# Zero rows written from SBUF during the projection, and the head merge moved one head earlier on GpSimd

## The chip, the cores and the metric

One core of a Trainium2 chip runs one program. The metric is the device time in microseconds (us). TensorE (PE in the profile), VectorE (DVE), ScalarE (ACT), GpSimd (POOL) and the queue engine SyncE (SP) each work through their own instruction list, and meet only at semaphores. Transfers are issued from SP, ACT and POOL and run on 16 shared DMA engines.

## The reference, cut to what matters

1024 tokens of width 1024 pass through two blocks. The change touches only the attention of the first one, and the memory that its mixture of experts scatters into:

```python
hn = rms_norm(h, norm_mix_g[layer])
proj = hn @ w_in[layer]                       # 24 column tiles of 128
y_dil = dilated_mixture_attention(...)        # 8 heads, dilations 1, 4, 16
y_na = neighbourhood_attention(...)           # 8 heads, 8 x 16 windows
h = h + concatenate([rms_norm(y_dil), rms_norm(y_na)]) @ w_out[layer]
h = h + hierarchical_moe(...)                 # top group, then top 2 of 4 experts
...
# dilated_mixture_attention: one softmax per pattern, merged by their log-sum-exps
weights = jax.nn.softmax(lses, axis=0)
return jnp.sum(weights[..., None] * outs, axis=0)
```

## The kernel before, in words

The whole program is written by hand as five instruction lists. The part around the change has three stages.

**Projection (about 15 to 320 us of the profile).** `parts_tile` computes one of 24 column tiles of the projection with 48 matmuls: each fp32 operand is split into two fp32r parts, and three products are summed. POOL splits the weights of each tile (`split`), and twelve tiles of a later weight too (`split_in2`). Tiles 0 to 15 are queries and keys (`U_QKV`), 16 to 23 values; after each value tile (`U_VT`) DVE scales it and TensorE transposes it (`U_V`). Four PSUM banks are used in turn; a bank is free when its `emptied` semaphore says so. ACT copies each result out (L1569). The norm's inverse roots come late: DVE makes a diagonal of them (`norm_inverse`, L1917), TensorE spreads it over all partitions (`norm_root`, L1065) after tile m == 10, and ACT copies the result to `RB` at its own step m == 10. Meanwhile DVE makes eight tables of rotations for the second block (`TURNS`, L2100 to L2109), and ACT sends table m - 6 to memory (L1575) after copying tile m; the copy of tile m + 1 therefore waits for table m - 6.

**Attention (about 320 to 585 us).** 16 heads of four units each, `u` = 0 to 63; heads 0 to 7 are dilated, 8 to 15 neighbourhood heads. At step t TensorE does `scores(t)` (L1100), `turn(t - 2)` (L1131) and `mix(t - 3)` (L1160). DVE adds the strip of biases and takes the maximum (`biased`, L2150) and copies results out (`head_out`); ACT takes the exponentials. For head h, POOL first converts keys and queries into fp32r parts (L831 to L835; keys into `KH`, `KL`), once the scores of head h - 2 are done since its buffers are those of that head. The parts stand on 64 partitions, and SP doubles them onto the other 64 (`double`, two copies `work_part<-work_part`, L668); `scores` of head h wait for both copies. POOL then issues the copy of head h's strip.

A dilated head has a near and a far result. The near part's rows go to memory and come back in another order: `store_rows` (`head_rows<-hT`, L673) waits for the second unit of the head, `load_rows` (`hT<-head_rows`, L680) waits until that store has landed. DVE computes the merging weights (`merge_diffs` at step 4h + 10, `merge_weights` at step 4h + 12, its last instruction L2185) with an exponential of ACT between them (step 4h + 11). POOL's `merge(h)` (three operations, L806 to L808) waits for them (`weights_ready`). On POOL `merge(h - 4)` stands behind the conversion of head h. `T_SQ` to `T_PART` are the steps at which ACT, DVE and TensorE begin to square, scale, turn and split the merged dilated heads; the first waits for all eight merges.

**Zeros.** The experts read token slots `x_slots` (31 blocks of 128 rows of 4 KB), which must be zero where no token is scattered. ACT issues one copy of 512 KB from an input array `zeros` at every second step t, 31 in all (L1638).

Of the kernel before, what the change touches and what calls it, by code (L numbers as in the profile page):

```python
# [7 lines left out]
P = 128  # L8
S = 1024
D = 1024  # L10
NT = D // P
# [13 lines left out]
NBLK = 2 * S // P + N_EXP - 1  # L25
# [62 lines left out]

def build(nc, xT, params, w_in, w_out, w_moe, w_in2, w_out2, w_up, w_down, dil_strip, na_strip, s5_b, s5_c, zeros, out):
    f32, i32, u32 = mybir.dt.float32, mybir.dt.int32, mybir.dt.uint32  # L90
# [10 lines left out]
    with ctx:  # L101
# [187 lines left out]
        def take(k):  # L289
            at[0] += k  # L290
            return at[0] - k
# [57 lines left out]
        mix_use = take(1)  # L349
        U_QKV += [take(1) for m in range(2, 11)]  # L350
        n_mix = add_late_norm(Hp, "norm_mix", [Wp[22], Wp[23], Wp[11]], mix_use, take(1), (BHI, [hTr[t][:, :] for t in range(NT)]))
        U_QKV += [take(1) for m in range(11, 16)]
        U_VT, U_V = [], []
# [6 lines left out]
        T_DIFF, T_EXP, T_WEIGHT = 10, 11, 12  # L360
        T_SQ, T_ROOT, T_SCALE, T_TURN, T_PART = 46, 50, 51, 53, 62
        use_s, use_t, use_o, use_f = {}, {}, {}, {}
# [191 lines left out]
        block = ctx.enter_context(nc.Block())  # L554

# [72 lines left out]
        def _(sp):  # L630
# [32 lines left out]
            def double(h):  # L663

                own, other = halves_of(h)
                for part, done_part in ((KH, 1), (KL, 3)):
                    sp.wait_ge(qk_parts, 4 * h + done_part)
                    sp.dma_start(part[h % 2][other, :].bitcast(f32), part[h % 2][own, :].bitcast(f32)).then_inc(dup_loaded[h % 2], 16)  # L668

            def store_rows(h):  # L670

                sp.wait_ge(heads_done, 4 * h + 2)
                sp.dma_start(head_rows[h % 2].rearrange("(u p r) e -> p r u e", u=2, r=NR), OB[h % 2].rearrange("p (r u) e -> p r u e", u=2)).then_inc(rows_stored, 16)  # L673

            def load_rows(h):

                sp.wait_ge(rows_stored, 16 * (h + 1))
                if h >= 2:
                    sp.wait_ge(merged, h - 1)
                sp.dma_start(OBN[h % 2], head_rows[h % 2].rearrange("(t p) e -> p t e", p=P)).then_inc(rows_loaded[h % 2], 16)  # L680
# [17 lines left out]
            for u, src in enumerate(units):  # L698
# [8 lines left out]
                if u == U_OUT:  # L707
                    sp.wait_ge(qkv_ready, 20)
                    sp.dma_start(v_rows.rearrange("(t p) e -> p t e", p=P), W[:, 16:24, 0:HALF]).then_inc(v_stored, 16)
                    double(0)  # L710
                    load_near_values()
                    double(1)
                    for h in range(2, NH):
                        if h < 10:
                            store_rows(h - 2)
                        double(h)
                        if h < 10:
                            load_rows(h - 2)
                if u == U_OUT + 2:
# [43 lines left out]
        def _(pool):  # L763
# [35 lines left out]
            def merge(h):  # L799

                far, rows = OBN[h % 2][:, :, 0:DH], bT[:, :, h * DH:(h + 1) * DH]
                w = [stats(h, 2 + n).unsqueeze(2).to_broadcast([P, NT, DH]) for n in range(2)]
                pool.wait_ge(qk_parts, 4 * (h + 5))
                pool.wait_ge(weights_ready, h + 1)
# [10 lines left out]
            for h in range(NH):  # L815
# [24 lines left out]
                pool.dma_start(STRIPS[h % 2], dil_strip[h] if h < 8 else na_strip[h - 8]).then_inc(strip_loaded[h % 2], 16)  # L840
                if 4 <= h < 12:
                    merge(h - 4)
            pool.wait_ge(mm_done, done(use_s[NU - 1]))
# [88 lines left out]
        def _(pe):  # L932
# [143 lines left out]
            for m in range(2, 16):  # L1076
                parts_tile(U_IN + m, U_QKV[m], *n_mix["parts"])
                if m == 10:
                    norm_root(n_mix)
# [422 lines left out]
        def _(act):  # L1502
# [48 lines left out]
            for m in range(24):  # L1551
                if m == 16:
                    for i in range(4):
                        act.wait_ge(turns_stored[i], 32)
                if m in (12, 14):
                    act.wait_ge(parked, 32 * (EARLY - 1 + (m - 12) // 2))
# [12 lines left out]
                act.activation(dst, src, ACT.Copy, scale=DH ** -0.5 if m < 8 else 1.0).then_inc(qkv_ready, 1)  # L1569
                if m == 10:  # L1570
                    act.wait_ge(root_spread, n_mix["spread"] + 1)
                    act.activation(RB, PS[bank(n_mix["root_use"])][:, :], ACT.Copy).then_inc(roots_copied, 1)
                if 6 <= m < 14:
                    act.wait_ge(turns_ready, m - 5)
                    act.dma_start(s5_turns[m - 6], TURNS[(m - 6) % 4]).then_inc(turns_stored[(m - 6) % 4], 16)  # L1575
# [54 lines left out]
            for t in range(NU + LAG_O):  # L1630
# [4 lines left out]
                if t % 4 == T_EXP % 4 and 0 <= t - T_EXP < DIL_UNITS:  # L1635
                    merge_exps((t - T_EXP) // 4)
                if t % 2 == 1 and t // 2 < NBLK:
                    act.dma_start(x_slots[t // 2 * P:(t // 2 + 1) * P, :], zeros).then_inc(slots_zeroed, 16)  # L1638
                if T_SQ <= t < T_ROOT:
# [162 lines left out]
            for c in range(2):  # L1802
                n = P_GLU + c
# [949 lines left out]
def pack(i):  # L2753
# [72 lines left out]
    for g in range(16):  # L2826
# [9 lines left out]
        "s5_b": bm.reshape(P, 2, 8 * P), "s5_c": cm.reshape(P, 512),  # L2836
        "zeros": np.zeros((P, D), f),
    }
# [14 lines left out]
```

## Time and profile before

| what | value |
|---|---|
| median of 3 runs | 2358.37 us (2353.43 to 2359.11) |
| profiled execution, its own time | 2359.11 us |
| profiled execution, span | 2357.3 us |
| TensorE busy | 2163.1 us, 92% |
| DVE / POOL / ACT busy | 1167.9 / 959.4 / 524.1 us |
| moved by DMA | 286.94 MB, mean 122 GB/s |
| granted clock, mean | 0.961 |

The span runs from the first to the last instruction; the time of the execution is 1.8 us longer. A TensorE share of 92% says that most stages are bound by it; what a change of other engines is worth is read from the gaps in TensorE's list and from what ended them. All times are from one profiled execution, and clock times are counted from the start of its span.

### The profile page before, as it was taken

The page shows a single profiled execution, that of the slowest core. Times are in us where ns is not written, and L with a number is a line of the kernel's source. Part 1 is how long each engine was busy: PE and PEld are TensorE (multiplying, and loading weights), DVE is VectorE, ACT ScalarE, POOL GpSimd, SP SyncE. Part 2 cuts the span into 40 slices and gives each one's busy share as a digit, 9 for nine tenths or more (in the row PEclk, how much of TensorE's full clock was granted, in tenths as well). Part 3 has the DMA queues.
Part 4 walks back from the last instruction along what each step waited for, and adds up shares of the span by engine and source line. Part 5 has one row for each costly group of instructions (what it writes and reads, how often), then busy time and mean ns, then how long its engine had stood idle before and what let it go on. Part 6 is the DMA issues. An engine that isn't in the chain of part 4 may idle for free.

```text
span 2357.3 us, 26335 instructions
## 1 busy us (share of the span) xinstructions
PE 2163.1 (92%) x10096; PEld 1698.4 (72%) x10096; DVE 1167.9 (50%) x1927; ACT 524.1 (22%) x903; POOL 959.4 (41%) x591
## 2 busy tenths in 40 slices
PE   7979989987993999996898998899999999999997
PEld 5857779987762666664574566588888888888875
DVE  7999554545222222225688975844431342243135
ACT  3000137766321111111320023321110110011011
POOL 5643255663446657103017740343323332332324
PEclk9989989988996999998999998999999999999998
DMA  6543146655437879326422210311111111111113
GB/s 251 192 165 125 64 114 159 156 154 163 166 153 289 303 268 354 128 83 221 174 72 107 105 38 18 126 45 45 54 34 56 54 38 52 54 50 41 54 31 112
DMA packets 78961, 286.94 MB, mean 122 GB/s; under 512 B 24136, under 2 KB 24264, under 8 KB 71176
## 3 DMA queue, kind: packets, MB, share of 16 engines
q1 hardware_dynamic: 60216, 189.50, 23.8%
q10 hardware_dynamic: 11072, 57.15, 6.8%
q0 software_dynamic: 7552, 38.60, 4.5%
q8 instruction: 84, 1.38, 0.2%
q14 instruction: 37, 0.30, 0.0%
HBM read 212.28 MB, written 80.81 MB: 124 GB/s over the span
## 4 chain that ended last, share of the span: by engine, by line
PE 70%; DVE 17%; issue 4%; POOL 4%; DMA 3%; ACT 3%; SPq 0%; ACTq 0%; DVEq 0%; POOLq 0%
PE ps L1002 13%; PE ps L1004 13%; PE ps L1006 13%; PE ps L1256 4%; PE ps L1160 3%; PE ps L1100 3%; PE ps L1240 2%; PE ps L1236 2%; PE ps L1131 2%; PE ps L1238 2%; PE ps L1237 2%; DVE small L1971 2%; DVE work L2107 2%; DVE work L2105 1%; DVE work L2109 1%
## 5 line engine op out<-in xcount | busy, mean ns | idle before, releaser
L1002 PE MATMUL ps<-work_part 128*128 128x512 f32 x1760 | 549.5, 394 | 18.2 <-ACT work L1569 15.6
L1006 PE MATMUL ps<-work_part 128*128 128x512 f32 x1760 | 543.3, 390 | 0.0
L777 POOL CAST work_part<-ring 128x1024 fp32r<-128x1024 f32 (+2 forms) x124 | 119.6, 964 | 763.1 <-PE ps L1006 633.5
L1002 PEld LDWEIGHTS ps<-work_part 128*128 128x128 f32 x1760 | 330.5, 189 | 93.6 <-ACT work L1569 17.3
L1006 PEld LDWEIGHTS ps<-work_part 128*128 128x128 f32 x1760 | 331.3, 188 | 69.2
L1004 PE MATMUL ps<-work_part 128*128 128x512 f32 x1152 | 354.7, 389 | 0.0
L781 POOL TENSOR_TENSOR work_part<-ring,work_part 128x1024 fp32r<-128x1024 f32 (+2 forms) x124 | 282.4, 2277 | 15.9 <-PE ps L1454 6.1
L1004 PEld LDWEIGHTS ps<-work_part 128*128 128x128 f32 x1152 | 216.3, 188 | 44.8
L1004 PE MATMUL ps<-hT_part,work_part 128*128 128x512 f32 x608 | 188.9, 392 | 0.0
L2228 DVE TENSOR_TENSOR hT<-ps,hT 128x1024 f32<-128x1024 f32 x40 | 49.0, 1224 | 261.5 <-PE ps L1006 245.0
L1004 PEld LDWEIGHTS ps<-hT_part,work_part 128*128 128x128 f32 x608 | 115.3, 190 | 24.6
L863 POOL TENSOR_TENSOR experts_lo<-pages,experts_hi 128x1024 fp32r<-128x1024 f32 x48 | 113.4, 2363 | 12.6 <-DMA pages<-w_moe 9.3
L1160 PE MATMUL ps<-work,hT 128*128 128x64 f32 x864 | 109.8, 281 | 5.9 <-ACT hT L1596 5.9
L1872 ACT ACTIVATE work<-ps,cst 128x1024 f32<-128x1024 f32 x22 | 26.6, 1208 | 398.6 <-DVE ps L2650 398.6
L1256 PE MATMUL ps<-pages,work 128*128 x248 | 111.6, 593 | 1.6 <-DVE work L2360 1.6
L1160 PEld LDWEIGHTS ps<-work,hT 128*128 128x128 f32 x864 | 107.7, 202 | 7.4 <-ACT hT L1596 5.3
L1100 PE MATMUL ps<-work_part 128*128 128x256 f32 (+2 forms) x416 | 88.6, 355 | 18.5 <-DMA work_part<-work_part 7.8
L2650 DVE TENSOR_TENSOR ps<-ps,cst 128x1024 f32<-128x1024 f32 x22 | 27.1, 1232 | 144.0 <-PE ps L1006 137.4
L984 PE MATMUL ps<-work_part 128*128 128x512 f32 x160 | 66.9, 418 | 32.6 <-DVE hT_part L1951 16.9
L2150 DVE CUSTOM_DVE_ANT_0 hT<-ps,hT 128x256 f32<-128x256 f32 (+1 forms) x130 | 52.4, 454 | 86.1 <-PE ps L1100 69.8
L1256 PEld LDWEIGHTS ps<-pages,work 128*128 128x128 f32 x248 | 47.0, 190 | 60.7 <-issue 60.7
L1100 PEld LDWEIGHTS ps<-work_part 128*128 128x128 f32 x416 | 74.2, 242 | 20.4 <-issue 16.4
(390 smaller groups left out, 3434.7 us busy)
## 6 DMA issues: line engine op xcount, KB each, us to landing
pages<-w_moe SPq DMA_DIRECT2D x16, 2048.0 KB, 9.3
ring<-w_up_units SPq DMA_DIRECT2D x44, 512.0 KB, 3.4
w_parts<-work_part SPq DMA_DIRECT2D x36, 512.0 KB, 3.6
work_part<-w_parts SPq DMA_DIRECT2D x36, 512.0 KB, 4.0
pages<-w_moe SPq DMA_DIRECT2D x16, 1024.0 KB, 7.0
x_slots<-zeros ACTq DMA_DIRECT2D x31, 512.0 KB, 4.6
work<-x_slots ACTq DMA_DIRECT2D x31, 512.0 KB, 6.0
y_slots<-work ACTq DMA_DIRECT2D x31, 512.0 KB, 2.7
```

The lines of the kernel that those rows point to most:

```text
L777: pool.tensor_copy(WHI[n % 2][:, 0:cols], w).then_inc(whi_ready, 1)
L781: pool.tensor_tensor(WLO[n % 2][:, 0:cols], w, WHI_F[n % 2][:, 0:cols], ALU.subtract).then_inc(wlo_ready, 1)
L863: lo = pool.tensor_tensor(XLOW[:, at_lo:at_lo + S], w, hi.bitcast(f32), ALU.subtract)
L984: mm = pe.matmul(pss[i][:, c], ws[i][0][:, w], hi[k][:, c], start=(k == 0), stop=(lo is None and k == last))
L1002: pe.matmul(ps[:, c], whi[:, w], hi[k][:, c], start=(k == 0), stop=False)
L1004: pe.matmul(ps[:, c], whi[:, w], lo[k][:, c], start=False, stop=False)
L1006: mm = pe.matmul(ps[:, c], wlo[:, w], hi[k][:, c], start=False, stop=(k == len(hi) - 1))
L1100: mm = pe.matmul(o, lhs, of_part(part), start=(part is keys[0]), stop=(part is keys[1]))
L1160: mm = pe.matmul(ps[:, s_ * DH:(s_ + 1) * DH], PT[u % 2][:, c:c + P], v, start=(n == 0), stop=(n == len(values) - 1))
L1256: mm = pe.matmul(ps[:, half * HALF:(half + 1) * HALF], HAT[b % 2][:, f * P:(f + 1) * P], xw[:, bass.ds(pages[b] + 4 * S + f * S + half * H ...
L2150: dve.tensor_tensor_reduce(out=SB[u % 3][:, at[s_]:at[s_ + 1]], in0=PS[bank(n)][:, c:c + w], in1=st[:, b:b + w], scale=-1.0, scalar=3.0e38 ...
L2228: dve.tensor_tensor(Hp[m], PS[bank(n0 + m)][:, :], Hp[m], ALU.add).then_inc(h_ready, 1)
```

## The change

Four things are changed together.

The 31 blocks of zeros are written from a 128 x 128 tile of zeros in SBUF, read eight times over for each row, by ACT after its copies of value tiles 16 to 22 (five blocks each, then one). The tile `ZERO` is a corner of the array that the last value copy (m == 23) overwrites, so ACT waits there for all 31. The input array is gone.

The norm's root is spread and copied after tile m == 6.

SP waits for all four conversions of a head before it issues the two copies that double it, and for heads 2 to 9 it does the store, the wait for its landing and the load of head h - 2 ahead of them.

POOL merges head h - 3 behind the conversion of head h, and `T_SQ` to `T_PART` come two steps earlier.

```diff
-        U_QKV += [take(1) for m in range(2, 11)]
+        U_QKV += [take(1) for m in range(2, 7)]
         n_mix = add_late_norm(Hp, "norm_mix", [Wp[22], Wp[23], Wp[11]], mix_use, take(1), ...)
-        U_QKV += [take(1) for m in range(11, 16)]
+        U_QKV += [take(1) for m in range(7, 16)]
...
-        T_SQ, T_ROOT, T_SCALE, T_TURN, T_PART = 46, 50, 51, 53, 62
+        T_SQ, T_ROOT, T_SCALE, T_TURN, T_PART = 44, 48, 49, 51, 60
...
+        ZERO = Wp[23][:, S - P:S]
...
             def double(h):
                 own, other = halves_of(h)
-                for part, done_part in ((KH, 1), (KL, 3)):
-                    sp.wait_ge(qk_parts, 4 * h + done_part)
+                sp.wait_ge(qk_parts, 4 * (h + 1))
+                for part in (KH, KL):
                     sp.dma_start(part[h % 2][other, :].bitcast(f32), part[h % 2][own, :].bitcast(f32)).then_inc(dup_loaded[h % 2], 16)
-            def store_rows(h):
+            def turn_rows(h):
                 sp.wait_ge(heads_done, 4 * h + 2)
                 sp.dma_start(head_rows[h % 2]..., OB[h % 2]...).then_inc(rows_stored, 16)
-            def load_rows(h):
                 sp.wait_ge(rows_stored, 16 * (h + 1))
                 if h >= 2:
                     sp.wait_ge(merged, h - 1)
...
                     for h in range(2, NH):
                         if h < 10:
-                            store_rows(h - 2)
+                            turn_rows(h - 2)
                         double(h)
-                        if h < 10:
-                            load_rows(h - 2)
...
-                pool.wait_ge(qk_parts, 4 * (h + 5))
                 pool.wait_ge(weights_ready, h + 1)
...
-                if 4 <= h < 12:
-                    merge(h - 4)
+                if 3 <= h < 11:
+                    merge(h - 3)
...
                 parts_tile(U_IN + m, U_QKV[m], *n_mix["parts"])
-                if m == 10:
+                if m == 6:
                     norm_root(n_mix)
...
                 if m == 16:
                     for i in range(4):
                         act.wait_ge(turns_stored[i], 32)
+                    link(act.activation(ZERO, ident, ACT.Copy, scale=0.0))
+                if m == 23:
+                    act.wait_ge(slots_zeroed, 16 * NBLK)
...
-                if m == 10:
+                if m == 6:
                     act.wait_ge(root_spread, n_mix["spread"] + 1)
...
+                for b in range(max(m - 16, 0) * 5, min(max(m - 15, 0) * 5, NBLK)):
+                    act.dma_start(x_slots[b * P:(b + 1) * P, :].rearrange("p (k n) -> p k n", n=P),
+                                  ZERO.unsqueeze(1).to_broadcast([P, NT, P])).then_inc(slots_zeroed, 16)
...
-                if t % 2 == 1 and t // 2 < NBLK:
-                    act.dma_start(x_slots[t // 2 * P:(t // 2 + 1) * P, :], zeros).then_inc(slots_zeroed, 16)
```

POOL's list around head 4 before. `work_part25` to `28`, `39` and `40` are the parts of keys and queries of even and odd heads; L831 to L835 are a conversion, L840 the strip's copy, L806 to L808 a merge:

```order
L831 CAST work_part28<-work 64x1024
L832 CAST work_part27<-work 64x1024
L834 TENSOR_TENSOR work_part40<-work,work_part28 64x1024
L835 TENSOR_TENSOR work_part27<-work,work_part27 64x1024
L840 DMA hT<-dil_strip 128x896
L831 CAST work_part26<-work 64x1024
L832 CAST work_part25<-work 64x1024
L834 TENSOR_TENSOR work_part39<-work,work_part26 64x1024
L835 TENSOR_TENSOR work_part25<-work,work_part25 64x1024
L840 DMA hT<-dil_strip 128x896
L806 TENSOR_TENSOR hT<-hT 128x8x64
L807 TENSOR_TENSOR work<-work,hT 128x8x64
```

The same place in the changed kernel, where the line numbers are five less:

```order
L826 CAST work_part28<-work 64x1024
L827 CAST work_part27<-work 64x1024
L829 TENSOR_TENSOR work_part40<-work,work_part28 64x1024
L830 TENSOR_TENSOR work_part27<-work,work_part27 64x1024
L835 DMA hT<-dil_strip 128x896
L801 TENSOR_TENSOR hT<-hT 128x8x64
L802 TENSOR_TENSOR work<-work,hT 128x8x64
L803 TENSOR_TENSOR work<-work,hT 128x8x64
L826 CAST work_part26<-work 64x1024
L827 CAST work_part25<-work 64x1024
L829 TENSOR_TENSOR work_part39<-work,work_part26 64x1024
L830 TENSOR_TENSOR work_part25<-work,work_part25 64x1024
```

The merge of head 0 stands ahead of the conversion of head 4 now, and was behind it.

SP's list from head 1 to head 2 before; L668 is the doubling, L673 the store of head 0's rows and L680 their load:

```order
L668 DMA work_part28<-work_part28 64x1024
L668 DMA work_part40<-work_part40 64x1024
L673 DMA head_rows<-hT 512x2x66
L668 DMA work_part26<-work_part26 64x1024
L668 DMA work_part39<-work_part39 64x1024
L680 DMA hT<-head_rows 128x8x66
```

And now (L669, L674, L678 for the same three):

```order
L669 DMA work_part28<-work_part28 64x1024
L669 DMA work_part40<-work_part40 64x1024
L674 DMA head_rows<-hT 512x2x66
L678 DMA hT<-head_rows 128x8x66
L669 DMA work_part26<-work_part26 64x1024
L669 DMA work_part39<-work_part39 64x1024
```

The load, with its wait for the store, has moved ahead of the two copies that double head 2.

## Rows read from the trace of the kernel before

**Rows 1.** Busy time by stretch: us, then PE, PEld, DVE, ACT, POOL, clock, DMA share, GB/s.

```profile
160.00:170.00 10.00, 9.28 (x35) 7.57 (x36) 9.36 (x37) 0.67 (x1) 0.00 (x0) 0.81 0.25 105
```

**Rows 2.** Timeline, projection: start us, us, engine, instruction, idle before and releaser.

```profile
98.40 1.03 ACT L1569 ACTIVATE work<-ps 128x1024 f32<-128x1024 f32 x1 [9.85 <-PE ps L1006]
...
119.85 1.23 DVE L1917 TENSOR_TENSOR work<-std,cst 128x1024 f32<-128x1024 f32 x1
...
144.62 1.96 PE L1065 MATMUL ps<-work,cst 128*128 128x512 f32 x4 [2.74 <-ACT work L1569]
160.72 1.22 PE L1002 MATMUL ps<-work_part 128*128 128x512 f32 x2 [14.14 <-ACT work L1569]
...
244.69 1.10 PE L1087 MATMUL ps<-cst,work 128*128 128x128 f32 x8 [4.01 <-DVE work L2122]
...
318.24 1.03 ACT L1569 ACTIVATE work<-ps 128x1024 f32<-128x1024 f32 x1 [10.78 <-PE ps L1087]
```

**Rows 3.** DMA: zeros from 320 to 600 us, their landings, `head_rows` from 374.5 to 376.7.

```profile
q10 hardware_dynamic: 992, 16.25, 19.7%
...
DMA to landing us min/median/max: 3.5/4.6/10.4
...
q1 hardware_dynamic: 1042, 0.27, 61.5%
```

**Rows 4.** Timeline of PE: first scores of heads 0 and 1.

```profile
322.82 5.73 PE L1100 MATMUL ps<-work_part 128*128 128x256 f32 x26 [1.11 <-ACT work L1569]
...
341.45 2.24 PE L1100 MATMUL ps<-work_part 128*128 128x256 f32 x8 [4.63 <-DMA work_part<-work_part]
```

**Rows 5.** Timeline of PE: first scores of heads 3, 8, 9, 10 and 11.

```profile
375.61 2.12 PE L1100 MATMUL ps<-work_part 128*128 128x256 f32 x8
...
459.54 0.83 PE L1100 MATMUL ps<-work_part 128*128 128x256 f32 x4
...
475.12 1.41 PE L1100 MATMUL ps<-work_part 128*128 128x256 f32 x4 [3.14 <-DMA work_part<-work_part]
...
491.12 0.84 PE L1100 MATMUL ps<-work_part 128*128 128x256 f32 x4
...
504.78 0.83 PE L1100 MATMUL ps<-work_part 128*128 128x256 f32 x4
```

**Rows 6.** Timeline of DVE: weights of heads 0, 6 and 7 ready.

```profile
380.73 0.17 DVE L2185 TENSOR_TENSOR hT<-hT,small 128x16 f32<-128x16 f32 x1
...
478.60 0.17 DVE L2185 TENSOR_TENSOR hT<-hT,small 128x16 f32<-128x16 f32 x1
...
496.95 0.17 DVE L2185 TENSOR_TENSOR hT<-hT,small 128x16 f32<-128x16 f32 x1
```

**Rows 7.** Timeline of POOL: conversion of head 4, merge of head 0.

```profile
373.27 1.03 POOL L831 CAST work_part<-work 64x1024 fp32r<-64x1024 f32 x1 [9.32 <-PE ps L1100]
...
377.79 2.36 POOL L835 TENSOR_TENSOR work_part<-work,work_part 64x1024 fp32r<-64x1024 f32 x1
...
383.17 1.19 POOL L808 TENSOR_TENSOR work<-work,hT 128x512 f32<-128x512 f32 x1
```

**Rows 8.** SP's issues for head 2; then landings of L673 and of L668.

```profile
350.65 0.68 SPq L673 DMA_DIRECT2D head_rows<-hT  x1
...
357.57 0.38 SPq L680 DMA_DIRECT2D hT<-head_rows  x1
...
DMA to landing us min/median/max: 6.6/6.9/7.6
...
DMA to landing us min/median/max: 2.8/6.3/16.8
```

**Rows 9.** Timeline of PE, first scores of head 2; waits of PE, 320 to 606 us.

```profile
358.83 2.12 PE L1100 MATMUL ps<-work_part 128*128 128x256 f32 x8
...
PE ps L1160 <- ACT hT L1596: 5.9, 6, 2.2
PE ps L984 <- DVE work L2163: 4.1, 1, 4.1
```

More of the change, by code:

```diff
@@ L86, with build @@
     PARTS_DONE.append(PARTS_DONE[-1] + len(parts_of(_u)) - 1)
-def build(nc, xT, params, w_in, w_out, w_moe, w_in2, w_out2, w_up, w_down, dil_strip, na_strip, s5_b, s5_c, zeros, out):
+def build(nc, xT, params, w_in, w_out, w_moe, w_in2, w_out2, w_up, w_down, dil_strip, na_strip, s5_b, s5_c, out):
     f32, i32, u32 = mybir.dt.float32, mybir.dt.int32, mybir.dt.uint32
@@ L2836, in pack @@
         "s5_b": bm.reshape(P, 2, 8 * P), "s5_c": cm.reshape(P, 512),
-        "zeros": np.zeros((P, D), f),
     }
```

## The prediction, as put on record

> **What bounds the kernel now.** I read the busy shares first (TensorE 92%), then the waits of TensorE up to 606 us, since nothing behind the attention is changed, then the timelines of each engine around each moved step. In the projection TensorE waits twice for ACT, 2.74 and 14.14 us, and once 4.01 us for DVE [rows 2]. These gaps cost nothing by themselves: ACT waits for DVE's tables of rotations, and the value tiles can go on only when DVE is through with them, at 244.69 [rows 2]. In the attention TensorE waits 4.63 us for the doubled parts of head 1 [rows 4] and 3.14 us for those of head 9 [rows 5]. Between them it is the bound: from head 3 (375.61) to head 8 (459.54) a head takes 83.93 / 5 = 16.8 us [rows 5]. The question is therefore whether anything that the change puts in series takes longer than 16.8 us a head.
>
> **The root at m == 6.** A tile takes TensorE 9.85 + 1.03 = 10.9 us (ACT's copies follow each other at that pace), and tile 6 is copied at 98.40 [rows 2], so TensorE is ready for the root by then. DVE's diagonal is ready at 119.85 + 1.23 = 121.1 [rows 2]. TensorE now idles until then, some 23 us, and has no more gaps: 11 tiles (7 to 15 and two of values) take 11 x 10.9 = 120 us, so with the root it is ready at about 242.5. The restart after a gap is slow for a while: at 160 to 170 us, after the 14.14 us gap, the granted clock was 0.81 on average [rows 1], so 1.9 us are lost, which gives 244.4. Before, the transposes began at 244.69 [rows 2]. The old gaps are traded for one, and DVE's list still sets the end. I take 0, between -2 (POOL is quiet beside DVE for part of the gap) and +4 (a longer slow stretch).
>
> **The zeros.** Before, 16.25 MB took 19.7% of 16 engines over 280 us [rows 3]: 882 engine-us, or 1.8 us a block on all 16. ACT's step in the value tiles is 10.78 + 1.03 = 11.8 us [rows 2], so five blocks need 8.9 us and fit. But a piece is 512 bytes now. The nearest row has pieces of 264 bytes: 61.5% of 16 engines over 2.2 us for 1042 of them [rows 3], 21 ns each. At that price a block of 1024 pieces takes 1.3 us; at the same price per byte, 41 ns, it takes 2.6 us, and five take 13 us, which falls 1.3 us behind in each of six steps. I take the first row's 1.8 us. The last block is issued after the copy of 318.24 [rows 2], at 319.3, beside the loads of the near values. Landing takes 4.6 to 10.4 us [rows 3], so ACT's last value copy (1.0 us) ends at 324.9 to 330.7 and the first scores start 2 to 8 us later than 322.82 [rows 4]. Head 1 had 4.63 us of waiting behind it [rows 4], and with no zeros in the queues its doubling lands earlier. So head 1 starts 2.5 us earlier to 3.3 us later; I take 0, and keep +11 for zeros that fell behind.
>
> **The merge on POOL, the main term.** `merge(h - 3)` waits for weights that DVE makes at its step 4h, that is, after the first scores of head h. The conversion of head h + 1 is queued behind it, then the doubling, then the scores of head h + 1. From first scores to first scores this is a closed chain:
> - first scores to weights: 380.73 + 0.17 - 375.61 = 5.3 us [rows 5, 6]
> - merge: 383.17 + 1.19 - 380.90 = 3.5 us [rows 6, 7]
> - conversion: 377.79 + 2.36 - 373.27 = 6.9 us [rows 7]
> - issue of the first copy and start of the second: 0.8 us (an issue takes about as long as the 0.68 us of L673 [rows 8])
> - landing of the second: 2.8 us when alone, 6.3 us in the median with zeros and a store ahead [rows 8]. The zeros are gone, but the strip's copy starts beside it; I take 3.3 us, near the lone one.
>
> Sum 19.8 us against 16.8. Before, the merge filled a hole in POOL's list (the conversion followed 9.32 us of idle time [rows 7]), and that cover is gone. Heads 4 to 8 lose 3.0 to 3.1 us each: +15.5 us (13 with 2.8 us, 30 with 6.3 us). That TensorE restarts at a lower clock is inside the chain's wait, not on top.
>
> Heads 9 to 11 took 15.6, 16.0 and 13.7 us (475.12 - 459.54, 491.12 - 475.12, 504.78 - 491.12 [rows 5]). Head 9 has the same chain: +4.2. For head 10 the weights came 478.77 - 475.12 = 3.65 us after the scores [rows 5, 6], chain 18.1, +2.1. For head 11 they took 6.0 us, behind a busy DVE; with 3.65 to 6.0 the chain is 18.1 to 20.5, +4.4 to +6.8, I take 5.5. Together +11.8. Later heads have no merge ahead of them.
>
> **The order on SP.** For head 2 the store is issued at 350.65, lands at 357.57 and the scores start at 358.83 [rows 8, 9]: 8.2 us. Now the doubling comes after the landing. The store's 6.6 to 7.6 us [rows 8] had zeros ahead and the doubling beside it. With nothing there it is at least what a lone doubling takes, 2.8 us. I take 4.3 (a guess between the ends, nearer to 2.8), then the load's issue 0.4, the two copies 0.7 + 3.3 and 0.2 for waking: 8.9, so +0.7 each for heads 2 and 3 (0 with 2.8 us, +3.3 with 6.9). From head 4 on the doubling waits for POOL anyway: the store is issued about 8.5 us after the previous head's first scores, and 8.5 + 4.3 + 0.4 is below the 15.7 us at which the conversion ends. With 6.9 us it is 15.8, level. Sum +1.3.
>
> In DMA: Bandwidth & Descriptors, section "Anatomy of one DMA", the Trainium skill says that most of a transfer's fixed cost of about 2.0 us is the wait for the target memory's write receipt, and adds the bytes at 436 GB/s: by that estimate the store lands after 2.6 us and this term would be 0, the sum 1.3 lower. The same rule speaks against the change: whatever is queued behind a store's landing pays that receipt.
>
> **What comes back.** TensorE waited 4.1 us for DVE at the end of the attention [rows 9], behind splits that now come two steps earlier: -3 (0 to -4.1). It waited 5.9 us in six pieces for ACT's copies [rows 9], mostly in heads 12 and 13; the longer waits let ACT catch up: -3 (0 to -5.9).
>
> **Sum.** 0 + 0 + 15.5 + 11.8 + 1.3 - 3 - 3 = +22.6 us on the profiled execution's own 2359.1 us: 2381.7. The median of the runs is 0.7 us below that execution, so 2382 stands for the median too.
>
> **Rivals.**
> - *POOL's chain is hidden, and the zeros were the cost.* If the chain is under 16.8 us a head (the merge's weights would have to come 3 us sooner), the waits for doubled parts (4.63 and 3.14 us) and the 4.1 us at the end go: 2359 - 12 = 2347. For it: both waits end on copies that shared the queues with zeros. Against it: a closed sum of measured pieces. 0.08.
> - *The chain is only just longer.* At 17.3 us a head (faster landings, weights sooner when DVE is idle) the heads lose 7 and get 6 back: 2360. 0.10.
> - *SP's order decides.* If the load and the strip keep the doubling at 6.3 us after its issue, eight heads lose 3 us more each: 2382 + 24 = 2406. For it: the median landing of all doublings; against it: the zeros were ahead of most. 0.12.
> - *The zeros don't keep up.* At 3.6 us a block, twice the old, 31 take 112 us from 247 on and hold the last value copy until 359: +36, so 2418. It decides from 2.4 us a block. 0.06. In DMA: Bandwidth & Descriptors, section "Specifications", the Trainium skill puts the smallest piece at full rate at 512 bytes, which is exactly this one; by that rule this rival falls away and the forecast stays.
>
> **How the numbers follow.** The forecast has 0.64, with its own range 2368 to 2396. A measurement of this kernel tells about 0.3%, 7 us, from no change. Faster: 0.08. Within 0.3%: 0.10 from the second rival. Slower: 0.64 + 0.12 + 0.06 = 0.82. The range 2358 to 2406 leaves out the first and last rival and the edges, less than 0.2.
>
> **What would show it.** Right: first scores of heads 4 to 8 stand 19 to 20.5 us apart, each after a wait on `work_part<-work_part`; POOL's merge waits for L2185's counterpart and the conversion follows it without idle time; TensorE idles once, before the root, and the value transposes still begin near 245. Wrong: heads 16.8 us apart (the chain is hidden), a doubling issued long after the conversion ends (SP decides), or ACT's last value copy later than 332 (zeros).

## The result and the profile after

The changed kernel takes 2420.85 us in the median of four runs (2419.21 to 2423.61), the kernel before, run beside it, 2358.74 us. The ratio is 1.0267, with a 95% interval from 1.0245 to 1.0288: 2.7% slower, some 62 us. The forecast was 2382 us with a range up to 2406, so the sign was right and the size was not.

TensorE is busy for 2177.0 us now and was for 2163.1, POOL for 955.9 and 959.4. So 14 us of the loss are the same matmuls run more slowly (the clock, below), and the rest is waiting. These are the waits of TensorE from 320 to 650 us in the changed kernel (us in total, times, longest):

```profile
PE ps L1095 <- DMA work_part<-work_part: 48.9, 9, 9.9
PE ps L1095 <- ACT work L1567: 11.2, 1, 11.2
...
PE ps L1155 <- ACT hT L1597: 5.2, 5, 2.0
PE ps L1165 <- DVE work L2195: 3.7, 1, 3.7
PE ps L979 <- DVE work L2162: 0.5, 1, 0.5
```

The first row is the doubled parts of a head, in heads 2 to 5 and 7 to 11; before, heads 1 and 9 alone waited for them [rows 4, 5]. The second is the last value copy, which now waits for the zeros. The first scores of the heads show where the time went (PE, L1095, heads 0 to 5, 8 to 12; head 12 before stands under it):

```profile
330.49 5.55 PE L1095 MATMUL ps<-work_part 128*128 128x256 f32 x26 [11.15 <-ACT work L1567]
342.53 2.21 PE L1095 MATMUL ps<-work_part 128*128 128x256 f32 x8
362.10 2.22 PE L1095 MATMUL ps<-work_part 128*128 128x256 f32 x8 [2.26 <-DMA work_part<-work_part]
381.83 2.22 PE L1095 MATMUL ps<-work_part 128*128 128x256 f32 x8 [1.97 <-DMA work_part<-work_part]
405.26 2.22 PE L1095 MATMUL ps<-work_part 128*128 128x256 f32 x8 [5.31 <-DMA work_part<-work_part]
428.23 2.23 PE L1095 MATMUL ps<-work_part 128*128 128x256 f32 x8 [4.62 <-DMA work_part<-work_part]
...
498.29 1.41 PE L1095 MATMUL ps<-work_part 128*128 128x256 f32 x4 [6.01 <-DMA work_part<-work_part]
519.69 1.41 PE L1095 MATMUL ps<-work_part 128*128 128x256 f32 x4 [7.31 <-DMA work_part<-work_part]
541.25 1.41 PE L1095 MATMUL ps<-work_part 128*128 128x256 f32 x4 [9.89 <-DMA work_part<-work_part]
562.25 1.41 PE L1095 MATMUL ps<-work_part 128*128 128x256 f32 x4 [6.61 <-DMA work_part<-work_part]
...
576.21 0.84 PE L1095 MATMUL ps<-work_part 128*128 128x256 f32 x4
```

```profile
514.82 0.84 PE L1100 MATMUL ps<-work_part 128*128 128x256 f32 x4
```

Against [rows 4, 5, 9], the span's 60.5 us fall apart like this:

| stretch, first scores to first scores | before | after | lost | forecast |
|---|---|---|---|---|
| start of head 0 | 322.82 | 330.49 | +7.7 | +2 to +8 |
| head 0 to 1 | 18.6 | 12.0 | -6.6 | gives it back |
| 1 to 3 (two heads) | 34.2 | 39.3 | +5.1 | +1.3 |
| 3 to 8 (five) | 83.9 | 116.5 | +32.5 | +15.5 |
| 8 to 11 (three) | 45.2 | 64.0 | +18.7 | +11.8 |
| 11 to 12 (one) | 10.0 | 14.0 | +3.9 | 0 |
| head 12 to the end of the span | | | -0.9 | -6 |

One head of that series, from head 4 to head 5, in POOL's list of the changed kernel:

```profile
410.42 1.03 POOL L801 TENSOR_TENSOR hT<-hT 128x512 f32<-128x512 f32 x1 [12.64 <-DVE hT L2184]
...
413.79 1.04 POOL L826 CAST work_part<-work 64x1024 fp32r<-64x1024 f32 x1
...
418.33 2.37 POOL L830 TENSOR_TENSOR work_part<-work,work_part 64x1024 fp32r<-64x1024 f32 x1
420.66 0.58 POOL L835 DMA_DIRECT2D hT<-dil_strip  x1
```

and in SP's:

```profile
415.23 0.63 SPq L674 DMA_DIRECT2D head_rows<-hT  x1
420.13 0.37 SPq L678 DMA_DIRECT2D hT<-head_rows  x1
420.73 1.10 SPq L669 DMA_DIRECT2D work_part<-work_part  x2
```

The merge waits for weights as forecast, and the conversion follows it with no idle time. But two queues close at the same moment: the store has landed at 420.13 and the conversion ends at 420.70. Then the two copies go out at 420.73 together with the strip's copy at 420.66, and TensorE starts only at 428.23, 7.5 us after the conversion's end, where 4.1 us were forecast.

### The profile page after: what moved, and what is told of

Its sections match the earlier page's. It is cut to its first block, busy times and chain, and to the rows that moved or that the text cites. A ratio compares the mean times of both kernels' runs of the same rounds, so it can differ in the third digit from the quotient of the medians.

```text
span 2417.8 us, 26338 instructions
## 1 busy us (share of the span) xinstructions
PE 2177.0 (90%) x10096; PEld 1707.9 (71%) x10096; DVE 1163.9 (48%) x1927; ACT 524.3 (22%) x904; POOL 955.9 (40%) x591
## 4 chain that ended last, share of the span: by engine, by line
PE 65%; DVE 17%; DMA 5%; POOL 5%; issue 4%; ACT 4%; SPq 0%; DVEq 0%; POOLq 0%; ACTq 0%
PE ps L997 13%; PE ps L999 13%; PE ps L1001 13%; PE ps L1251 4%; PE ps L1235 2%; PE ps L1231 2%; DMA work_part<-work_part 2%; PE ps L1233 2%; PE ps L1095 2%; PE ps L1232 2%; DVE work L2104 1%; DVE work L2106 1%; PE ps L1155 1%; DVE small L1970 1%; DVE work L2108 1%
## 5 line engine op out<-in xcount | busy, mean ns | idle before, releaser
L1001 PEld LDWEIGHTS ps<-work_part 128*128 128x128 f32 x1760 | 330.7, 188 | 69.1
L777 POOL TENSOR_TENSOR work_part<-ring,work_part 128x1024 fp32r<-128x1024 f32 (+2 forms) x124 | 282.3, 2277 | 15.9 <-PE ps L1449 6.1
L1095 PE MATMUL ps<-work_part 128*128 128x256 f32 (+2 forms) x416 | 90.2, 364 | 67.6 <-DMA work_part<-work_part 48.9
L999 PEld LDWEIGHTS ps<-hT_part,work_part 128*128 128x128 f32 x608 | 114.7, 189 | 24.2
L1095 PEld LDWEIGHTS ps<-work_part 128*128 128x128 f32 x416 | 75.1, 246 | 70.0 <-issue 58.3
L1155 PEld LDWEIGHTS ps<-work,hT 128*128 128x128 f32 x864 | 112.6, 209 | 6.4 <-ACT hT L1597 3.6
```

The source lines that it names most:

```text
L777: pool.tensor_tensor(WLO[n % 2][:, 0:cols], w, WHI_F[n % 2][:, 0:cols], ALU.subtract).then_inc(wlo_ready, 1)
L999: pe.matmul(ps[:, c], whi[:, w], lo[k][:, c], start=False, stop=False)
L1001: mm = pe.matmul(ps[:, c], wlo[:, w], hi[k][:, c], start=False, stop=(k == len(hi) - 1))
L1095: mm = pe.matmul(o, lhs, of_part(part), start=(part is keys[0]), stop=(part is keys[1]))
L1155: mm = pe.matmul(ps[:, s_ * DH:(s_ + 1) * DH], PT[u % 2][:, c:c + P], v, start=(n == 0), stop=(n == len(values) - 1))
```

## Experiments

Ratios are to the kernel before, run on the same chip in the same batch; 0.01 is 23.6 us.

**Undoing one queue at a time.** First the changed kernel with the merge put back.

```diff
-                if 3 <= h < 11:
-                    merge(h - 3)
+                if 4 <= h < 12:
+                    merge(h - 4)
...
```

(with it, the old steps `T_SQ` to `T_PART` and the merge's old wait come back).

> The changed kernel with the merge put back to where it was (merge of head h - 4 behind the conversion of head h, the old step numbers T_SQ to T_PART, the old wait); zeros, root and SP's order stay changed. Theory A (two series on two engines, each longer than the 16.8 us that TensorE needs for a head; the longer one sets the pace): now SP's series alone is left. Its store is issued about 8.5 us after the first scores of the head before, lands 4.9 us later, then the load's issue (0.4), the two copies of the doubling (0.7 and 3.4 to 4.0) and 1.3 us until TensorE starts: 19.5 us a head for heads 2 to 9, where before had 16.8 (head 9: 15.6). That is 8 x 2.8 = +22, so about 2380 us (2374 to 2388). Theory B (the merge ahead of the conversion is the whole cost from head 4 on): heads 4 to 9 fall back to 16.8 us, only heads 2 and 3 cost about 3 us each, so about 2362 us. Theory C (SP's order is what made the heads 22 us long): it stays near 2415 us.

Measured: 2388.09 us, ratio 1.0123 (1.0107 to 1.014). The upper end of theory A's range: putting the merge back took 33 of the 62 us away. Its SP issues for head 5:

```profile
413.60 0.63 SPq L674 DMA_DIRECT2D head_rows<-hT  x1
418.03 0.37 SPq L678 DMA_DIRECT2D hT<-head_rows  x1
418.44 1.23 SPq L669 DMA_DIRECT2D work_part<-work_part  x2
```

Head 5 starts at 423.77, and head 4 had started at 403.62: SP's series alone makes 20.2 us where theory A said 19.5, since POOL is not late here (it had issued the strip of head 5 at 405.65). The five heads from head 3 to head 8 take 21.1 us each. Then SP's order put back, with the early merge kept.

```diff
-                            turn_rows(h - 2)
+                            store_rows(h - 2)
                         double(h)
+                        if h < 10:
+                            load_rows(h - 2)
```

(with it, the two waits `4 * h + done_part` of the doubling come back).

> The changed kernel with SP's order put back (store, doubling with its two waits, load); zeros, root and the early merge stay changed. Theory A: heads 2 and 3 fall back to 16.8 us (-6 us in all), heads 4 to 11 stay at 21 to 23 us since POOL's series from the weights through the merge and the conversion to the doubling is untouched; the first copy of the doubling is issued a little earlier, but the second sets the start. About 2412 us (2405 to 2417). Theory C (SP's order sets the heads): heads 4 to 9 fall to 17 to 18 us, so about 2375 us.

Measured: 2373.14 us, ratio 1.0065 (1.0048 to 1.0082). Theory A missed by 39 us, and with it the forecast's main term. PE and SP of this kernel at heads 4 and 5, the landings of its doublings from 384 to 500 us, and one row of DVE:

```profile
399.55 2.15 PE L1100 MATMUL ps<-work_part 128*128 128x256 f32 x8 [0.26 <-DVE work L2172]
...
416.75 2.14 PE L1100 MATMUL ps<-work_part 128*128 128x256 f32 x8 [0.28 <-DVE work L2172]
```

```profile
408.10 0.63 SPq L674 DMA_DIRECT2D head_rows<-hT  x1
409.06 3.89 SPq L669 DMA_DIRECT2D work_part<-work_part  x2
...
DMA to landing us min/median/max: 2.8/2.9/3.9
```

```profile
412.62 2.37 DVE L2180 TENSOR_TENSOR hT<-small,hT 128x8 f32<-128x8 f32 x1
```

The merge stands ahead of the conversion here too, yet the head takes 17.2 us. The reason lies in which conversions the doubling needs: keys only, the first and third of four. The second copy goes out at 412.5 (the pair is through at 412.95), after three conversions, while POOL still works on the fourth (2.4 us), and 2.4 us ahead of the strip's copy, so it lands in 2.9 us, at 415.4. That is 15.9 us behind the first scores of head 4, less than TensorE's own 16.8, and TensorE starts 1.3 us later still: it no longer waits for the doubled parts, but for the copy L2172 of DVE. DVE was late by the row above, an operation on 128 x 8 elements that took 0.17 us in the kernel before. Here it began and ended with POOL's fourth conversion (412.55 to 414.96). So POOL's series reaches TensorE through DVE: 5.09 (weights) + 3.36 (merge) + 6.96 (four conversions) + 1.79 (DVE's next unit) = 17.20 us. That the conversion holds DVE up is read from these times; no run takes it away.

**The early merge alone**, in the kernel before (and once more without zeros beside the attention, below).

> The kernel before with the early merge alone (merge of head h - 3 behind the conversion of head h, and the step numbers); zeros from memory during the attention, root and SP's order as before. Theory A: heads 4 to 11 take 21 to 23.5 us for 129.2 / 8 = 16.1 on average: +45 to +55 us, and here each doubling also has zeros beside it, so about 2410 us (2402 to 2420). The prediction's own sum for this part alone, with its 3.3 us of landing: +27, less 6 given back, 2380 us. Theory C: no loss without the new order on SP, about 2358 us.

Measured: 2367.03 us, ratio 1.0046 (1.0028 to 1.0065), some 11 us: far below theory A and below the forecast's own sum, and not the zero of theory C. The part that the forecast called its main term is a small cost when the waits stay apart.

**Which of SP's two edits?** The joined wait was taken out of the changed kernel:

```diff
-                sp.wait_ge(qk_parts, 4 * (h + 1))
-                for part in (KH, KL):
+                for part, done_part in ((KH, 1), (KL, 3)):
+                    sp.wait_ge(qk_parts, 4 * h + done_part)
```

> The changed kernel, but the two copies of the doubling wait for their own conversions again (the first for one, the second for three of the four); the store and the load stay ahead of them. Theory F: the wait for the store's landing and the wait for all four conversions are two doors of equal height; taking one away gives nothing. In the changed kernel the load is issued 14.8 us after the first scores of the head before, all four conversions are done after 15.4 us, three of them after 13.0 us, so the doubling comes at most 0.4 us sooner for eight heads: 2415 to 2420 us. Rival G (the wait for the fourth conversion is the dear part, 2.4 us a head and the strip's copy beside it, 2.6 us a head): eight heads get some 5 us each back, about 2382 us.

Measured: 2410.19 us, ratio 1.0221 (1.0198 to 1.0244). And the other way round, the new order taken out and the joined wait left:

> The changed kernel with the store and the load back around the doubling, but the doubling still waits for all four conversions of a head. Theory F: with the early merge the conversions end 15.4 us after the first scores of the head before, and the doubling, issued together with the strip's copy, needs 6 us to land and 1.4 us more until TensorE starts, so that heads 4 to 11 stay at 21 to 23 us; heads 2 and 3 get 3 us each back: 2408 to 2415 us, against 2373 us with the waits split. Rival H (the joined wait costs only the 2.4 us of the fourth conversion a head, not the landing beside the strip): 2373 + 8 x 2.4 = about 2392 us. Rival I (the store ahead of the doubling is the whole cost): about 2375 us.

Measured: 2410.18 us, ratio 1.0226 (1.0206 to 1.0245). Theory F holds in the second run, and the first is 5 us below its range: with both edits gone the kernel is at 1.0065, with either one left it is within 0.5% of the changed kernel's 1.0267. F had missed one thing in the first run, 10 us of gain. First scores of heads 9 to 11 there:

```profile
527.36 1.41 PE L1095 MATMUL ps<-work_part 128*128 128x256 f32 x4 [5.15 <-DMA work_part<-work_part]
...
542.68 1.43 PE L1095 MATMUL ps<-work_part 128*128 128x256 f32 x4 [3.13 <-DVE work L2162]
...
558.03 0.83 PE L1095 MATMUL ps<-work_part 128*128 128x256 f32 x4 [0.70 <-DMA work_part<-work_part]
```

Heads 10 and 11 have no store ahead of their doubling, so only the joined wait held them: 15.3 us each, not the 21.6 and 21.0 us of the changed kernel.

**Each of SP's edits alone, in the kernel before.** The joined wait:

> The kernel before with one edit: both copies of the doubling wait for all four conversions. Theory P (the joined wait costs only where the conversions are late; with the merge behind them they end some 12 us before the scores of the same head start): no loss in heads 2 to 8, at most 1 to 2 us each in heads 9 to 11, whose period is 13.7 to 16 us: 2358 to 2363 us. Rival Q (the doubling is issued beside the strip's copy in every head and lands late everywhere): +2.5 us in each of ten heads, about 2380 us.

Measured: 2361.34 us, ratio 1.0022 (1.0006 to 1.0038); theory P. The new order:

> The kernel before with SP's new order alone (store, wait for its landing, load, then the doubling with its two separate waits). Theory T: SP's series makes heads 2 to 9 about 20 us long by itself; with zeros in the queues the store and the doubling land later than in the changed kernel (6.6 to 7.6 and about 6 us), so up to 23 us a head: eight heads x 3 to 6 us, 2382 to 2405 us, and 2390 us as the single value. Rival U (it needs the joined wait or the early merge to hurt): 2358 to 2363 us.

Measured: 2416.27 us, ratio 1.0253 (1.0233 to 1.0274). In the kernel before, with zeros in the queues, this one reordering costs nearly as much as the whole change, more even than the upper end of theory T. Its SP and PE rows for head 5:

```profile
424.94 0.63 SPq L673 DMA_DIRECT2D head_rows<-hT  x1
431.45 0.36 SPq L677 DMA_DIRECT2D hT<-head_rows  x1
431.86 1.23 SPq L668 DMA_DIRECT2D work_part<-work_part  x2
```

```profile
415.28 2.23 PE L1095 MATMUL ps<-work_part 128*128 128x256 f32 x8 [6.23 <-DMA work_part<-work_part]
...
439.01 1.28 PE L1095 MATMUL ps<-work_part 128*128 128x256 f32 x4 [5.70 <-DMA work_part<-work_part]
```

9.7 us from first scores to the store's issue, 6.5 us until it has landed, 0.4 us, and 7.2 us from the doubling's issue to the scores: 23.7 us a head. A part of this is the zeros beside it: in the changed kernel with the merge put back, where no zeros are left, the same steps took 10.0, 4.4, 0.4 and 5.3 us, and the kernel was 1.2% slower. So neither SP's order nor the early merge explains the changed kernel alone. With the merge put back, the strip is issued long before the doubling (405.65 and 418.44 for head 5); with the early merge, both go out together.

**The strip's copy beside the doubling.** In the changed kernel the strips' bytes were left out for heads 4 to 11:

```diff
+                if 4 <= h < 12:
+                    pool.dma_start(STRIPS[h % 2][:, 0:8], strip[:, 0:8]).then_inc(strip_loaded[h % 2], 16)
...
```

> The changed kernel, but the strips of heads 4 to 11 are copied with 8 columns only instead of 896, so that those heads add the biases of older strips: that part of the computation is left out. Its POOL issue stays, its bytes go. Theory D (the strip's copy, issued by POOL in the moment in which SP issues the doubling, is what makes the doubling land after 6 us instead of 3.4): eight heads get 2.6 us each back, -21 us, so about 2400 us. Rival E (the landing of 6 us is the doubling's own cost, or comes from POOL's issue): no change, 2415 to 2421 us.

Measured: 2396.08 us, ratio 1.0167 (1.015 to 1.0184): theory D. The same, with everything computed, by issuing the strip's copy ahead of the conversion from head 4 on:

> The changed kernel, but from head 4 on POOL issues the strip's copy of a head ahead of its conversion and not behind it; everything is computed. Theory D (the strip's copy beside the doubling makes it land after 6.3 us in place of 3): eight heads get 2.5 us back each and pay 0.6 us for the issue that now stands ahead of the conversion, and the shorter waits of TensorE give some of its clock back: 2402 us (2396 to 2408), near the 2396 us of the run without the strips' bytes. Rival V (POOL's issue in front of the conversion delays it as much as the landing gains): 2417 to 2422 us.

Measured: 2403.04 us, ratio 1.0199 (1.0179 to 1.0218): theory D again. Landings of the doubling from 384 to 500 us, in the changed kernel, without the strips' bytes, and with the strip first:

```profile
DMA to landing us min/median/max: 5.4/6.3/7.9
```

```profile
DMA to landing us min/median/max: 3.2/4.0/5.0
```

```profile
DMA to landing us min/median/max: 2.9/3.6/4.0
```

The median falls from 6.3 to 4.0 and 3.6 us. In DMA: Bandwidth & Descriptors, section "Queues, rings and completion order", the Trainium skill says that each DMA engine takes turns between the queues that have work for it; a copy started in the same moment on another queue then shares every engine. The landings agree with that.

**Zeros and root.** The zeros of the changed kernel alone, in the kernel before:

> The kernel before with the zeros alone changed (written from the tile in SBUF after value tiles 16 to 22, with the wait at m == 23). Theory J: the wait at m == 23 holds the first scores back by 8 to 13 us, of which the vanished waits for doubled parts (4.63 us at head 1, 3.14 us at head 9) give back 7 to 8: about 2361 us (2356 to 2367). Rival K (the later start is all given back, since DVE and ACT set the rest of the attention): 2352 us or less.

Measured: 2361.33 us, ratio 1.0023 (1.0009 to 1.0036): theory J. The wait of TensorE behind m == 23 is 16.7 us there.

The root alone:

> The kernel before with the root alone moved to m == 6. Theory N: DVE's list sets the end of the projection, so the value transposes begin near 245 us as before, and TensorE's idle time is only put together into one piece: 2358 us (2354 to 2362). Rival O (the one long idle time costs the clock more than the three short ones, or ACT's earlier copies let DVE go on sooner): 4 to 8 us more or less.

Measured: 2357.54 us, ratio 1.0005 (0.9991 to 1.002): theory N.

**What is good in the change.** Zeros out of the attention's queues, without a tile that must be waited for:

```diff
+                for b in range(5 * (m - 16) + (m > 16), 5 * (m - 15) + 1) if 16 <= m < 22 else []:
+                    act.dma_start(x_slots[b * P:(b + 1) * P, :], zeros).then_inc(slots_zeroed, 16)
...
-                if t % 2 == 1 and t // 2 < NBLK:
-                    act.dma_start(x_slots[t // 2 * P:(t // 2 + 1) * P, :], zeros).then_inc(slots_zeroed, 16)
```

> The kernel before, whose zeros are still copied from the input array, but issued after the copies of value tiles 16 to 21 (six blocks, then five each) in place of every second step of the attention; no tile in SBUF, no wait. Theory L (the copies of zeros in the queues delay the doublings of heads 1 and 9): these waits go, no new one comes since no buffer hangs on them: 2350 us (2346 to 2354). Rival M (these waits end on the doubling's own landing and on POOL's and DVE's pace): no change, 2356 to 2360 us.

Measured: 2353.14 us, ratio 0.9978 (0.9962 to 0.9994): theory L. With the root at m == 6 added:

> The kernel before with its own zeros issued after value tiles 16 to 21 and the root moved to m == 6. Both theories on the root say no change against the zeros alone: 2353 us (2350 to 2357). If it is 2349 us or less, the early root frees something that the zeros had hidden.

Measured: 2349.69 us, ratio 0.9956 (0.994 to 0.9972). A little under the 2350 us that was the lower end of what was expected. This beats both kernels: 0.4% under the one before. Its interval overlaps with that of the zeros alone, so whether the root adds anything is open. With the early merge added to the zeros instead:

> The kernel before with its own zeros issued after value tiles 16 to 21, and with the early merge; SP's order and waits as before. Theory R: POOL's series with the split waits is 17.2 us a head whether or not zeros are beside it, against 16.8 us in heads 4 to 8 and 12.7 to 13.7 us in heads 9 to 11: 2353 + 2 + 11 - 4 = about 2362 us. Rival S (what the early merge alone cost, 8 us, came from doublings that landed late beside zeros): 2353 to 2355 us.

Measured: 2364.9 us, ratio 1.0021 (1.0006 to 1.0036), 0.43% above the same kernel without the merge: theory R. The merge's cost doesn't come from zeros beside the doubling. Heads 4 to 7 take 17.2 us here too, with the same long operation on DVE, but that is only 2.4 us from head 3 to head 8. The larger part, 10.8 us, is lost from head 8 to head 12: heads 9 and 11 begin behind waits of 2.37 and 3.97 us for their doubled parts, where the same kernel without the merge had one of 0.32 us. At the end of the attention 7.2 us come back.

## Why the prediction was right or wrong

**Root, right.** `norm_root` starts at 115.69 after 17.16 us of idle time, and the value transposes at 244.27, 0.4 us from where they were [rows 2]:

```profile
115.69 3.78 PE L1060 MATMUL ps<-work,cst 128*128 128x512 f32 x4 [17.16 <-DVE work L1916]
...
244.27 1.10 PE L1082 MATMUL ps<-cst,work 128*128 128x128 f32 x8 [2.70 <-DVE work L2121]
```

**Zeros, the term about right, its tail under-sized.** The queue took 69.1% of 16 engines over 83 us, 1.85 us a block, where 1.8 was taken. It was no 3.6, so the rival of zeros that don't keep up fell away. The bound of 10.4 us for the last block's landing was too low:

```profile
316.26 0.52 ACTq L1572 DMA_DIRECT2D x_slots<-work  x1
329.42 1.02 ACT L1567 ACTIVATE work<-ps 128x1024 f32<-128x1024 f32 x1 [12.14 <-DMA x_slots<-work]
```

It took 13.1 us, beside the loads of the values. Head 1 took it back as argued (+1.1 us left), but the part alone is 5 us slower, not 0. The wait also differs from one execution to the next: 11.2 us for TensorE here, and up to 18.7 us in other runs with the same zeros.

**The main term failed in its landing, and in what it was charged to.** The pieces up to the conversion measured as forecast: weights 5.1 us (5.3), merge 3.4 (3.5), conversion 6.9 (6.9). The landing was set at 3.3 us "near the lone one", although the same sentence had the strip's copy beside it. Landings of the two copies of this head:

```profile
DMA to landing us min/median/max: 6.0/6.4/6.9
```

The second copy, issued at 421.2, is the one with 6.9 us, and TensorE starts 0.1 us behind it. Together 7.5 us from the conversion's end and not 4.1, so 22.9 us a head and not 19.8. The rival "SP's order decides" had just this landing of 6.3 us and gave 2406; it was the better price, though still 15 us short.

The sum counted all four conversions ahead of the doubling. That is right for the changed kernel, but it is the joined wait on SP that makes it so. The forecast booked those 2.4 us, and the collision with the strip that follows from them, under the merge and gave SP's joined wait no price at all. Counted by the runs, merge alone is 0.46%, joined wait alone 0.22%, both together with root and zeros 2.26%. The merge's step was mis-sized in the other direction by itself: with the waits apart, the doubled parts are there after 15.9 us and not 19.8.

**SP's order, 1.3 us, was the step that was most wrong.** In the kernel before it alone costs 2.5%. In the changed kernel with the merge put back, where the zeros are gone, SP's two edits with zeros and root cost 1.2%, some 29 us. The prediction asked only whether the store's landing comes before the end of the conversion in the changed kernel, and found it level in the worst case; it was (420.13 against 420.70). It didn't ask what SP's series costs by itself: store's issue 10.0 us after the first scores (8.5 taken), landing 4.9 (4.3), the doubling's 7.5 (4.0). For heads 2 and 3, where POOL plays no part, the two heads lost 5.1 us, not 1.3. In the kernel before, the doubling was queued ahead of the store's landing and ended up hidden. By the figures of the Trainium skill (DMA: Bandwidth & Descriptors, section "Anatomy of one DMA — SWDGE (gpsimd) path"), which are for transfers that GpSimd issues, the prediction estimated this store of SP at 2.6 us. The trace has 4.4 to 5.2 us for it in heads 3 to 7:

```profile
DMA to landing us min/median/max: 4.4/5.1/5.2
```

**The clock was said to be inside the wait, which is true of POOL's series only.** The stretch of heads 3 to 7 after, the same heads before, and the same heads with SP's edits undone (us, PE, PEld, DVE, ACT, POOL, clock, DMA share, GB/s):

```profile
382.00:498.00 116.00, 95.38 (x660) 94.92 (x660) 49.06 (x220) 60.21 (x185) 52.51 (x40) 0.83 0.29 67
```

```profile
376.00:460.00 84.00, 84.00 (x663) 83.78 (x663) 42.98 (x220) 60.45 (x186) 52.62 (x41) 1.00 0.62 155
```

```profile
382.00:469.00 87.00, 85.23 (x666) 84.41 (x664) 54.51 (x220) 59.99 (x185) 52.66 (x40) 1.00 0.36 85
```

The same 660 matmuls take 95.4 us in place of 84.0 at a mean clock of 0.83. 1.00 is 2.4 GHz, and 0.83 is a mixture with the lower level, 0.50 or 1.2 GHz. Head 5 shows the price best (the same columns, the whole head):

```profile
428.00:452.00 24.00, 23.77 (x129) 23.80 (x129) 8.24 (x44) 10.48 (x34) 10.45 (x8) 0.59 0.28 65
```

Behind its wait of 4.62 us the granted clock is 0.50 from 428 to 444 us. The head takes 24.2 us, nearly all of it matmuls. The doubled parts of head 6 have landed at 451.4, and it starts at 452.41 without a wait. The store is issued after the second unit of the head, so slower scores lengthen SP's series too: a wait of 5 us feeds the next one. This feedback is argued from the times; no run holds the clock fixed. With gaps of some 0.3 us the clock stays at 1.00.

**What comes back, -6, came, and was lost again: -0.9 in all.** The first matmul behind the attention, before and after:

```profile
586.30 0.76 PE L984 MATMUL ps<-work_part 128*128 128x512 f32 x1 [4.11 <-DVE work L2163]
```

```profile
640.53 0.47 PE L979 MATMUL ps<-work_part 128*128 128x512 f32 x1 [0.50 <-DVE work L2162]
```

From the first scores of head 12 that is 71.5 us before and 64.3 after: 7.2 us came back. From there to the end of the span 6.3 us were lost, and no term stood for them. 3.7 us of these are a new wait for L2195; the rest is not traced. It goes with the early merge: zeros and merge without SP's edits lose 6.4 us there against the zeros alone. The waits for ACT's copies went from 5.9 to 5.2 us only.

**Not counted at all:** +3.9 us from head 11 to head 12, without any wait of TensorE in it. It is the clock alone, after a wait of 6.61 us (0.50 until 570 us); the stretch after and, below it, before:

```profile
562.00:576.00 14.00, 13.75 (x80) 13.49 (x81) 5.35 (x24) 9.45 (x26) 2.34 (x4) 0.69 0.29 71
```

```profile
504.80:514.80 10.00, 10.00 (x84) 9.83 (x84) 5.38 (x24) 7.95 (x23) 7.24 (x6) 1.00 0.69 206
```

What stays open: of the 6.9 us in which the second copy of the doubling landed, the strip was tested. With the merge put back, so with the load 0.4 us ahead but without the strip, it was 4.6 us; issued by itself with SP's edits undone, 2.9 us. How the 1.7 us between these two split between the load and the first copy was not tested.

## What to carry to other kernels

Close every loop on its own engine, from an event back to the same event one round later, and compare each with the bound's period before asking whether they overlap: two waits that open at the same moment hide each other. Here SP's joined wait or its new order undone alone gave back some 10 of 62 us, and both together 48. A queue that issues in order turns a wait for a landing into a wait for all that is behind it; put the transfer on which the bound engine waits ahead of any landing. When a wait is moved to a later event, look at what else is issued at that event, since the two transfers then land together.

## What the runs showed of the hardware

- A 256 KB copy from SBUF to SBUF landed after 2.9 us when it went out by itself (head 5, SP's edits undone), after 4.6 us as the second of a pair right behind the load of rows (merge put back), and after 6.9 us as the second of such a pair with a 448 KB strip started within 0.1 us of the first (changed kernel).
- In the last two of these TensorE started some 0.1 us after the second copy had landed (428.1 and 428.23, 423.7 and 423.77).
- An operation of DVE on 128 x 8 elements took 0.17 us in the kernel before and 2.37 us, with SP's edits undone, beside a conversion of POOL that reads two arrays; both ended at 415.0.
- Issuing the zeros from SBUF in pieces of 512 bytes held ACT's queue 1541 ns an issue in the median, and up to 5419; from the input array it was 611 ns, and the 31 blocks took 57.0% in place of 69.1% of the engines over the same 83 us. No run separates the size of the pieces from their source:

```profile
L1572 ACTq DMA_DIRECT2D x_slots<-work x31: 520/1541/5419, 247.5 to 316.3; - x31
```

```profile
L1574 ACTq DMA_DIRECT2D x_slots<-zeros x31: 496/611/923, 248.0 to 310.2; - x31
```

- TensorE at 82% busy, with a wait of some 5 us in four of five heads, had a mean granted clock of 0.83; right behind a wait of 6.61 us, and with no further gap, it had 0.69 over 14 us.
